# Token numbers of the first three experts by a matrix product, and their rows turned before the last shared product

## The chip, the cores and the metric

The kernel runs on one core of a Trainium2 chip: TensorE (matrix products), VectorE, ScalarE, GpSimd, SyncE and 16 DMA engines. The metric is the device time of one execution in microseconds (us). Before the change it is 1510.32 us, the median of 3 runs (1510.07 to 1510.35).

## The reference

One layer of a hybrid encoder on 544 tokens (512 of a prompt, 32 of a running stream), width 1024: a recurrent mixing part, then a shared MLP and a mixture of 64 experts, of which each token takes 8. The change touches the routing and the start of the experts. Cut to that (float32 throughout):

```
h1 = layer_norm(alpha * x + mix)                        # 544 x 1024
scores = sigmoid(h1 @ router_w)                         # 544 x 64
idx, gw = top 8 of the best 4 of 8 groups, gw normalised * 2.5
shared = (silu(h1 @ sh_w_gate) * (h1 @ sh_w_up)) @ sh_w_down
def one_block(rows, gates, e):                          # the tokens that chose expert e
    xb = h1_pad[rows]
    h = silu(xb @ w_gate[e]) * (xb @ w_up[e])           # 1024 -> 256
    return (h @ w_down[e]) * gates[:, None]
y = layer_norm(alpha * h1 + shared + sum over a token's 8 experts of one_block)
```

## The kernel before

The program has four stages, each with code for five engines that run in their own program order and meet at semaphores. There is no scheduler: the order on an engine is the order in the code. The change lies where the third stage (`mixing_stage`: output projection, first norm, routing, shared MLP) passes into the fourth part, `expert_stage`; `mixing_and_experts` emits both into one block.

**Routing.** The 544 tokens are five tiles, four of 128 tokens and one of 32, worked in the order `ORDER = (2, 3, 4, 0, 1)`. For each tile VectorE chooses 8 experts per token (`choose`), TensorE counts with a triangular matrix how many earlier tokens chose the same expert (`ranks`), and VectorE turns that into a slot number (`place`). GpSimd then scatters the tile's entries (token number, row, weight) with 8 indirect DMAs (L1958) into a slot table in device memory, 40 in all. When all 40 have landed it reads the first 128 slots of every expert back into SBUF (`mem.ids`, L1963), and with these token numbers gathers the rows of h1 of experts 0, 1 and 2 (L1433).

**Shared MLP.** TensorE ends the stage with five products `shared_down(i)` (L1677, 8 matmuls of 512 columns for 128 tokens), into bank pairs 4-5, 0-1, 4-5, 2-3, 4-5; VectorE adds each to the residual (`add_shared`, L1888) and SyncE stores it (L1582). `shared_down(2)` and `(4)` wait until the bank pair 4-5 was read. Between them VectorE makes the low halves of expert 0's weights (`split_first`, L2062); ScalarE makes the high halves (L2058). `list_extra` (L1895 to L1912) finds experts with more than 128 tokens.

**Experts.** Weights and rows are split into a high and a low part, and each product is three matmuls. For expert b TensorE does `up(b)` (24 matmuls, L2168 to L2170), `transpose_rows(b + 1)` (8, L2153), `down(b - 1)` (L2188) and `transpose_hidden(b)` (L2178). Ahead of `up(b)` stand the split of the rows (`read_rows` on ScalarE L2249, `split_rows` on VectorE L2304) and of the weights (`split(b, u)`, two halves, ScalarE L2240, VectorE L2295). In VectorE's order `split(1, 0)` and `split(1, 1)` stand ahead of `hidden` of expert 0 (L2322) and `split_rows(1)`. The split weights of expert 1 lie on SBUF that the mixing stage worked in (tiles of h1, entries of the slot table), so VectorE first waits for all residual stores. Expert 1's splits need no wait for the slot table of their own: they come after rows that were gathered with it.

Of the kernel before, what the change touches and what calls it, by code (L numbers as in the profile page):

```python
# [28 lines left out]
P = 128  # L29
# [25 lines left out]
RANKS = (TILES + 1) * P  # L55
EXTRA = T * TOPK // (P + 1) + 1
# [1420 lines left out]
def mixing_stage(nc, mem, dram, route, spent, ctx, work):  # L1477
# [35 lines left out]
    h1 = [take(D) for _ in range(TILES + 1)]  # L1513
    assert at <= n_work
# [15 lines left out]
    s_extra, s_extra_row, s_v = sem("extra_blocks"), sem("extra_blocks_rows"), sem("mix_vector_steps")  # L1530
    s_listed, s_ids, s_extra_listed = sem("entries_listed"), sem("slot_ids_loaded"), sem("extra_blocks_listed")
# [52 lines left out]
    def tensor(pe):  # L1584
# [102 lines left out]

        def extra_rows():
            pe.wait_ge(s_extra, 1)
            for i in range(2):  # L1690
                last = nc.tensor.matmul(mem.bank[7][0:1, 2 * P + P * i:3 * P + P * i], route.extra_col[:, i:i + 1],
                                        C("ident"), start=True, stop=True)
# [110 lines left out]
    def vector(dve, split_first):  # L1803
# [4 lines left out]
        steps.link(nc.vector.tensor_copy(entry.rearrange("p t j c -> p (t j c)"), C("entries")))  # L1808

# [42 lines left out]
        def place(i):  # L1852

            t, w = ORDER[i], tiles[ORDER[i]][2]
            dve.wait_ge(s_rank, i + 1)
            steps.link(nc.vector.tensor_tensor(
# [4 lines left out]
            dve.wait_ge(s_placed, i + 1)  # L1861

# [88 lines left out]
    def gpsimd(pool):  # L1951
        pool.sem_clear(spent)
        pool.wait_ge(mem.cleared, 16 * (TILES + 1))
        for i, t in enumerate(ORDER):
            w = tiles[t][2]
            pool.wait_ge(s_placed, i + 1)
# [8 lines left out]
        for t in range(TILES + 1):  # L1965
            pool.wait_ge(s_h1out[t], 16)
        pool.wait_ge(s_mix, 2 * DC)
# [4 lines left out]
    return dict(sync=sync, tensor=tensor, scalar=scalar, vector=vector, gpsimd=gpsimd, read=s_acc, stored=s_accout,  # L1972
                extra=s_extra_listed)


def expert_stage(nc, mem, dram, route, ctx, mixed):
# [47 lines left out]
    s_mixed_read, s_mixed_stored, s_extra_listed = mixed["read"], mixed["stored"], mixed["extra"]  # L2024

# [116 lines left out]

    def tensor(pe):
        def transpose_rows(b):
            if b == NE:
                return
            pe.wait_ge(s_rows[b % ROWS], 16 * (b // ROWS + 1))
            if b:
                pe.wait_ge(s_xlo, 2 * b)
# [497 lines left out]
```

## Time and profile before

| what | us |
|---|---|
| median of 3 timed runs | 1510.32 |
| the profiled execution, as timed | 1508.65 |
| its span in the profile | 1506.8 |
| TensorE busy in it | 1443.4 (96%) |
| VectorE busy | 981.8 (65%) |
| ScalarE busy | 622.8 (41%) |
| GpSimd busy | 342.2 (23%) |

The profile is of one execution; the time outside its span is 1508.65 - 1506.8 = 1.85 us. All times below are counted from the start of the span. The mixing stage's last products run from about 769 to 787 us, the experts from 793 to 1443 us. "PE" is TensorE, "PEld" its weight loads, "DVE" VectorE, "ACT" ScalarE, "POOL" GpSimd, "SP" SyncE; L12 is line 12 of the kernel. "PEclk" is the granted TensorE clock: 1.00 is 2.4 GHz, 0.50 is 1.2 GHz.

### The profile page before, as it was taken

Reading aid. Unit: us, or ns where it says so; the run is one execution under the profiler, and the core shown is the slowest. Engines: PE = TensorE matmul, PEld = TensorE weight load, DVE = VectorE, ACT = ScalarE, POOL = GpSimd, SP = SyncE. Lnnn points to the kernel's source line nnn. Section 1 sums busy time; section 2 is a strip of 40 time slices with the busy share of each in tenths; the row PEclk is TensorE's granted clock in tenths of the full one; section 3 lists DMA queues with packets and bytes.
Section 4 is the critical chain, followed back from the end, with each engine's and each line's share of the span. In section 5 each row is a group of like instructions: output and inputs, shape, how many; then the busy total and the mean of one; then the engine's idle time right before and its main releaser. Section 6 shows DMA issues by size and latency. Waiting matters only on the chain. (4 is left out here: it accounts for less than half of the span.)

```text
span 1506.8 us, 21066 instructions
## 1 busy us (share of the span) xinstructions
PE 1443.4 (96%) x8120; PEld 1148.9 (76%) x8120; DVE 981.8 (65%) x1767; ACT 622.8 (41%) x967; POOL 342.2 (23%) x219
## 2 busy tenths in 40 slices
PE   7999999999989988999999999999999999999967
PEld 5999999997988887788756667766776677666723
DVE  5648877518566676027877767776777667766638
ACT  3566333333424423001115555555555655565400
POOL 0000000003143230002452333333333333333200
PEclk9999999998999998999999999999999999999989
DMA  5212222210000001800628999999999999999667
GB/s 207 82 60 86 94 87 84 84 45 2 2 1 1 29 1 63 339 15 19 265 91 328 368 373 366 375 373 373 372 366 366 369 361 367 370 363 369 243 273 287
DMA packets 55641, 313.27 MB, mean 208 GB/s; under 512 B 15168, under 2 KB 16192, under 8 KB 36096
## 3 DMA queue, kind: packets, MB, share of 16 engines
q1 hardware_dynamic: 35792, 276.19, 48.5%
q0 software_dynamic: 19760, 35.89, 6.3%
q8 instruction: 56, 0.92, 0.2%
q14 instruction: 33, 0.27, 0.1%
HBM read 301.37 MB, written 42.12 MB: 228 GB/s over the span
## 5 line engine op out<-in xcount | busy, mean ns | idle before, releaser
L2104 POOL DMA_INDIRECT expert_rows<-lru,slot_ids x64 | 157.0, 2453 | 303.0 <-DVE lru L2311 296.4
L318 PE MATMUL bank<-x_hi,w_hi 128*128 128x274 f32 x768 | 223.8, 291 | 0.0
L320 PE MATMUL bank<-x_hi,w_lo 128*128 128x274 f32 x768 | 222.9, 290 | 0.0
L319 PE MATMUL bank<-x_lo,w_hi 128*128 128x274 f32 x768 | 221.9, 289 | 0.0
L2295 DVE TENSOR_TENSOR gate_up_lo<-wide,gate_up_hi 128x2048 fp32r<-128x2048 f32 x84 | 192.1, 2287 | 41.9 <-ACT gate_up_hi L2240 41.9
L2168 PE MATMUL bank<-gate_up_hi,rows_hi 128*128 128x512 f32 x512 | 206.7, 404 | 2.5 <-issue 1.5
L2169 PE MATMUL bank<-gate_up_lo,rows_hi 128*128 128x512 f32 x512 | 200.9, 392 | 0.0
L2170 PE MATMUL bank<-gate_up_hi,rows_lo 128*128 128x512 f32 x512 | 200.4, 391 | 0.0
L2240 ACT ACTIVATE gate_up_hi<-wide 128x2048 fp32r<-128x2048 f32 x84 | 161.1, 1919 | 0.0
L318 PEld LDWEIGHTS bank<-x_hi,w_hi 128*128 128x128 f32 x768 | 144.9, 189 | 0.8 <-issue 0.5
L319 PEld LDWEIGHTS bank<-x_lo,w_hi 128*128 128x128 f32 x768 | 145.0, 189 | 0.3
L320 PEld LDWEIGHTS bank<-x_hi,w_lo 128*128 128x128 f32 x768 | 145.0, 189 | 0.0
L2267 ACT ACTIVATE zt<-bank 128x256 f32<-128x256 f32 x64 | 24.7, 385 | 274.0 <-PE bank L2170 274.0
L2168 PEld LDWEIGHTS bank<-gate_up_hi,rows_hi 128*128 128x128 f32 x512 | 96.6, 189 | 21.8 <-issue 1.8
L2170 PEld LDWEIGHTS bank<-gate_up_hi,rows_lo 128*128 128x128 f32 x512 | 96.6, 189 | 21.4
L2169 PEld LDWEIGHTS bank<-gate_up_lo,rows_hi 128*128 128x128 f32 x512 | 96.8, 189 | 18.0
L2295 DVE TENSOR_TENSOR gate_up_lo<-kept_wide,gate_up_hi 128x2048 fp32r<-128x2048 f32 x42 | 96.0, 2287 | 21.1 <-ACT gate_up_hi L2240 20.0
L1433 POOL DMA_INDIRECT zt<-h_rows,slot_ids x64 | 66.2, 1034 | 132.4 <-PE bank L2153 124.6
L2304 DVE TENSOR_TENSOR rows_lo<-bank,rows_hi 128x512 fp32r<-128x512 f32 x128 | 82.6, 686 | 21.0 <-ACT rows_hi L2249 21.0
L502 DVE TENSOR_TENSOR w_lo<-w_out_first,w_hi 128x1024 fp32r<-128x1024 f32 x48 | 58.7, 1223 | 56.1 <-ACT w_hi L393 55.0
L2322 DVE TENSOR_TENSOR zt<-zt,bank 128x256 f32<-128x256 f32 x64 | 27.0, 421 | 101.8 <-ACT zt L2267 101.8
L1172 POOL TENSOR_TENSOR delta_work<-consts,decay 128x1024 f32<-128x1024 f32 (+1 forms) x5 | 8.4, 1672 | 340.0 <-POOLq L201 329.7
(334 smaller groups left out, 2593.0 us busy)
## 6 DMA issues: line engine op xcount, KB each, us to landing
wide<-in_w_exp SPq DMA_DIRECT2D x43, 2048.0 KB, 15.0
kept_wide<-in_w_exp SPq DMA_DIRECT2D x21, 2048.0 KB, 14.8
w_out_first<-in_w_in SPq DMA_DIRECT2D x48, 512.0 KB, 3.4
wide<-in_w_exp SPq DMA_DIRECT2D x22, 1024.0 KB, 13.3
w_out_first<-in_w_exp SPq DMA_DIRECT2D x21, 1024.0 KB, 13.5
kept_rows<-in_w_exp SPq DMA_DIRECT2D x21, 1024.0 KB, 13.4
expert_rows<-expert_rows SPq DMA_DIRECT2D x5, 1536.0 KB, 20.4
wide<-in_w_out SPq DMA_DIRECT2D x5, 1024.0 KB, 8.7
```

What stands on the lines that cost most here:

```text
L318: nc.tensor.matmul(out, wh[:, k, :], x_hi[:, k, at], start=(k == 0), stop=False)
L319: nc.tensor.matmul(out, wh[:, k, :], x_lo[:, k, at], start=False, stop=False)
L320: last = nc.tensor.matmul(out, wl[:, k, :], x_hi[:, k, at], start=False, stop=(k == DC - 1))
L502: nc.vector.tensor_tensor(w_lo[m % 2], w_raw[m % 2], w_hi[m % 2], ALU.subtract).then_inc(s_wlo, 1)
L1433: return pool.indirect_dma_start(out=into, out_offset=None, in_=dram["h1"], in_offset=bass.IndirectOffsetOnAxis(ap=index, axis=0), bounds_ ...
L2104: return pool.indirect_dma_start(out=dram["expert_rows"], out_offset=bass.IndirectOffsetOnAxis(ap=index, axis=0), in_=source, in_offset=No ...
L2168: nc.tensor.matmul(out, x_hi[i][:, k, :], w_hi[i][:, at], start=(k == 0), stop=False)
L2169: nc.tensor.matmul(out, x_hi[i][:, k, :], w_lo[i][:, at], start=False, stop=False)
L2170: last = nc.tensor.matmul(out, x_lo[i][:, k, :], w_hi[i][:, at], start=False, stop=(k == DC - 1))
L2240: nc.scalar.activation(half(w_hi[b % 2], u), half(w_gu[b % RAW], u), ACT.Copy).then_inc(s_whi, 1)
L2295: nc.vector.tensor_tensor(half(w_lo[b % 2], u), half(w_gu[b % RAW], u), half(w_hi[b % 2], u), ALU.subtract).then_inc(s_wlo, 1)
L2304: nc.vector.tensor_tensor(x_lo[b % 2][:, at, :], in_fours(mem.bank[h]), x_hi[b % 2][:, at, :], ALU.subtract).then_inc(s_xlo, 1)
```

## The change

- `place(i)` makes three more small VectorE results per tile: the rank of the tile's tokens in experts 0, 1 and 2 (`first_rank`, 128 x 3), and from it two copies of the slot number (`first_at`, for the lower and the upper 64 slots), negative where the expert was not chosen.
- `mark_first`: three VectorE comparisons of 128 x 640 elements that make a 0/1 table in bf16: which token stands in which of the 128 slots.
- `first_tokens`: 15 matmuls of 2 columns on TensorE, between `shared_down(0)` and `shared_down(1)`, that sum token numbers into slots; `list_first` turns the sums into token numbers.
- `list_extra` now stands behind `list_first`, and `shared_hidden(3)` ahead of both.
- GpSimd gathers the rows of experts 0 to 2 with these numbers, before it scatters the last tile's entries.
- `transpose_rows(0)` moves ahead of `shared_down(4)`, `split_rows(0)` ahead of `add_shared(4)`, and `transpose_rows(1)` into the middle of `up(0)`.
- ScalarE's and VectorE's `split(1, u)` wait for the slot table (`s_ids`), ScalarE's for the last `shared_down` too.

TensorE at the end of the mixing stage, from the last `shared_up` half on; `states` holds the shared down weights, `zt` the gathered rows, `mixing_work` the stage's tiles, `bank` a PSUM bank. Before:

```order
L1661 MATMUL bank<-mixing_work 128x256 x8
L1677 MATMUL bank<-states,mixing_work 128x512 x8
L1677 MATMUL bank<-states,mixing_work 32x512 x4
L1677 MATMUL bank<-states,mixing_work 128x512 x4
L1691 MATMUL bank<-consts,routing 1x128 x2
L1677 MATMUL bank<-states,mixing_work 128x512 x4
L2153 MATMUL bank<-consts,zt 128x128 x8
L2168 MATMUL bank<-gate_up_hi,rows_hi 128x512
```

Here the rows of expert 0 are turned (L2153) behind the last shared product. (The trace counts two matmuls for each L1677.) The same place after the change:

```order
L1669 MATMUL bank<-mixing_work 128x256 x8
L1685 MATMUL bank<-states,mixing_work 128x512 x4
L1701 MATMUL bank<-mixing_work 128x2 x15
L1685 MATMUL bank<-states,mixing_work 128x512 x4
L1685 MATMUL bank<-states,mixing_work 32x512 x4
L1685 MATMUL bank<-states,mixing_work 128x512 x4
L1710 MATMUL bank<-consts,routing 1x128 x2
L2206 MATMUL bank<-consts,zt 128x128 x8
L1685 MATMUL bank<-states,mixing_work 128x512 x4
L2235 MATMUL bank<-gate_up_hi,rows_hi 128x512
```

The 15 small products stand behind the first shared product, and the turn of expert 0's rows (now L2206) ahead of the last one. GpSimd at the end of the mixing stage (`slot_table` written by the scatters, `slot_ids` read back from it, `zt` the gathered rows), before:

```order
L2382 UNCONDITIONAL_BRANCH
L1952 ISA
L1958 DMA slot_table<-mixing_work 40960x4 x40
L1963 DMA slot_ids<-slot_table 128x256
L1433 DMA zt<-h_rows,slot_ids 128x1024 x6
L2104 DMA expert_rows<-lru,slot_ids 4352x1024
```

All 40 scatters, the read back, then gathers. After the change:

```order
L2443 UNCONDITIONAL_BRANCH
L2003 ISA
L2016 DMA slot_table<-mixing_work 40960x4 x32
L1434 DMA zt<-h_rows,mixing_work 128x1024 x3
L2016 DMA slot_table<-mixing_work 40960x4 x8
L2021 DMA slot_ids<-slot_table 128x256
L1434 DMA zt<-h_rows,slot_ids 128x1024 x3
L2158 DMA expert_rows<-lru,slot_ids 4352x1024
```

Three gathers moved in front of the last 8 scatters, and with these the read back stands behind three gathers.

The diff, cut to its core:

```diff
+        def first_tokens():
+            pe.wait_ge(s_first_hot, 1)
+            for e in range(ROWS):
+                for t in range(TILES + 1):
+                    last = nc.tensor.matmul(mem.bank[7][:, NE + 2 * e:NE + 2 * e + 2],
+                                            first_hot[:, e, 2 * t:2 * t + 2, :].rearrange("p c s -> p (c s)"),
+                                            token_parts[:, t, :], start=(t == 0), stop=(t == TILES))
+            last.then_inc(s_first_sum, 1)
...
         for i in range(TILES + 1):
             shared_down(i)
+            if i == 0:
+                first_tokens()
             if i == 3:
                 extra_rows()
+                pe.wait_ge(s_acc, 2)
+                turn_first_rows()
...
             dve.wait_ge(s_rank, i + 1)
+            steps.link(nc.vector.scalar_tensor_tensor(first_rank[0:w], mem.bank[7][0:w, 0:ROWS], 1.0,
+                                                      masked[0:w, 0:ROWS], ALU.add, ALU.mult))
+            for c in range(2):
+                nc.vector.tensor_scalar(first_at[0:w, :, 2 * t + c], first_rank[0:w], -1.0 - NE * c, None, ALU.add)\
+                    .then_inc(s_first_at, 1)
...
+        def mark_first():
+            dve.wait_ge(s_first_at, 2 * TILES + 2)
+            for e in range(ROWS):
+                last = nc.vector.tensor_tensor(
+                    first_hot[:, e], C("experts").unsqueeze(1).to_broadcast([P, 2 * (TILES + 1), NE]),
+                    first_at[:, e, :].unsqueeze(2).to_broadcast([P, 2 * (TILES + 1), NE]), ALU.is_equal)
+            last.then_inc(s_first_hot, 1)
+
+        def list_first():
+            dve.wait_ge(s_first_sum, 1)
+            sums = mem.bank[7][:, NE:NE + 2 * ROWS].rearrange("p (e c) -> p e c", c=2)
+            steps.link(nc.vector.tensor_scalar(first_rank, sums[:, :, 0], NO_TOKEN, None, ALU.add))
+            nc.vector.tensor_tensor(first_ids, first_rank, sums[:, :, 1], ALU.add).then_inc(s_first_ids, 1)
...
         place(4)
+        mark_first()
+        shared_hidden(3)
+        list_first()
         list_extra()
-        shared_hidden(3)
         for i in range(TILES + 1):
             add_shared(i)
             if i < TILES:
                 split_first(i)
+            if i == TILES - 1:
+                split_first_rows()
...
         for i, t in enumerate(ORDER):
             w = tiles[t][2]
+            if i == TILES:
+                for other in range(TILES + 1):
+                    pool.wait_ge(s_h1out[other], 16)
+                pool.wait_ge(s_mix, 2 * DC)
+                pool.wait_ge(s_first_ids, 1)
+                for b in range(ROWS):
+                    read_tokens(pool, dram, mem.rows[b], first_ids[:, b:b + 1]).then_inc(mem.rows_gathered[b], 16)
             pool.wait_ge(s_placed, i + 1)
...
         pool.wait_ge(s_ids, 16)
-        for b in range(ROWS):
-            read_tokens(pool, dram, mem.rows[b], route.ids[:, b, 0:1]).then_inc(mem.rows_gathered[b], 16)
...
         def up(b):
             i = b % 2
+            if b == 0:
+                pe.wait_ge(s_mixed_read, TILES)
...
+                if b == 0 and k == DC // 2:
+                    transpose_rows(1)
...
-        transpose_rows(0)
-        pe.wait_ge(s_mixed_read, TILES + 1)
         for b in range(NE):
             up(b)
-            transpose_rows(b + 1)
+            if b:
+                transpose_rows(b + 1)
+            else:
+                pe.wait_ge(s_mixed_read, TILES + 1)
...
         read_rows(0)
+        act.wait_ge(s_mixed_down, TILES + 1)
+        act.wait_ge(s_ids, 16)
         for u in range(2):
             split(1, u)
...
-        split_rows(0)
         dve.wait_ge(s_mixed_stored, 16 * (TILES + 1))
+        dve.wait_ge(s_ids, 16)
         for u in range(2):
             split(1, u)
```

## Rows read from the trace of the kernel before

**Rows 1.** Stretches: length, busy by engine (count), granted clock, DMA share, GB/s

```profile
812.00:1440.00 628.00, 625.54 (x2609) 436.78 (x2607) 442.13 (x433) 345.51 (x369) 216.04 (x121) 1.00 0.94 358
738.90:740.60 1.70, 0.01 (x1) 0.00 (x0) 1.60 (x4) 1.09 (x2) 0.52 (x1) 1.00 0.97 414
787.00:789.50 2.50, 0.22 (x1) 0.00 (x0) 1.67 (x4) 0.00 (x0) 1.75 (x2) 1.00 0.67 190
793.10:796.30 3.20, 3.16 (x8) 2.51 (x9) 2.08 (x1) 2.82 (x2) 0.34 (x1) 0.50 0.99 393
595.80:601.60 5.80, 5.80 (x12) 4.13 (x13) 4.96 (x20) 0.00 (x0) 0.00 (x0) 0.50 0.85 322
```

**Rows 2.** Timeline of PE: start, length, line, shapes, count, [idle before, releaser]

```profile
332.36 2.84 PE L776 MATMUL bank<-consts,w_out_first 128*128 128x1 f32 x24
...
740.62 4.19 PE L1661 MATMUL bank<-mixing_work 128*128 128x291 f32 x16 [1.71 <-DVE mixing_work L1869]
...
765.17 0.31 PE L1684 MATMUL bank<-chosen,ones_bf 128*128 128x64 bf16 x5
...
768.85 14.21 PE L1677 MATMUL bank<-states,mixing_work 128*128 128x512 f32 x32
782.99 0.60 PE L1691 MATMUL bank<-consts,routing 128*1 128x128 f32 x4
783.52 3.70 PE L1677 MATMUL bank<-states,mixing_work 128*128 128x512 f32 x8
789.72 1.97 PE L2153 MATMUL bank<-consts,zt 128*128 128x128 f32 x8 [2.50 <-DMA zt<-h_rows,slot_ids]
793.14 0.77 PE L2168 MATMUL bank<-gate_up_hi,rows_hi 128*128 128x512 f32 x1 [1.46 <-issue]
...
802.82 0.50 PE L2168 MATMUL bank<-gate_up_hi,rows_hi 128*128 128x512 f32 x1 [1.02 <-DVE rows_lo L2304]
...
808.40 1.03 PE L2153 MATMUL bank<-consts,zt 128*128 128x128 f32 x8
```

**Rows 3.** Timeline of DVE

```profile
720.28 0.69 DVE L1856 TENSOR_TENSOR mixing_work<-mixing_work,bank 128x512 f32<-128x512 f32 x1 [11.16 <-PE bank L1644]
...
761.89 0.69 DVE L1838 TENSOR_TENSOR mixing_work<-consts,mixing_work 128x512 f32<-128x512 f32 x1
...
768.01 0.23 DVE L1895 COPY routing<-bank 128x64 f32<-128x64 f32 x1
...
771.56 0.15 DVE L1912 TENSOR_SCALAR routing<-routing 128x1 f32<-128x1 f32 x1
...
772.49 1.28 DVE L1888 SCALAR_TENSOR_TENSOR mixing_work<-mixing_work,bank 128x512 f32<-128x512 f32 x2 [0.43 <-PE bank L1677]
...
777.12 1.22 DVE L2062 TENSOR_TENSOR gate_up_lo<-wide,gate_up_hi 128x1024 fp32r<-128x1024 f32 x1
...
794.22 4.49 DVE L2295 TENSOR_TENSOR gate_up_lo<-kept_wide,gate_up_hi 128x2048 fp32r<-128x2048 f32 x2 [1.18 <-DMA residual_rows<-mixing_work]
800.89 0.42 DVE L2322 TENSOR_TENSOR zt<-zt,bank 128x256 f32<-128x256 f32 x1 [2.18 <-ACT zt L2267]
```

**Rows 4.** Timeline of ACT

```profile
792.22 3.71 ACT L2240 ACTIVATE gate_up_hi<-kept_wide 128x2048 fp32r<-128x2048 f32 x2
```

**Rows 5.** Timeline of POOL

```profile
768.86 0.97 POOL L1958 DMA_INDIRECT slot_table<-mixing_work  x1 [0.30 <-issue]
...
777.33 1.85 POOL L1958 DMA_INDIRECT slot_table<-mixing_work  x1 [0.30 <-issue]
...
781.92 0.59 POOL L1963 DMA_DIRECT2D slot_ids<-slot_table  x1 [1.46 <-DMA slot_table<-mixing_work]
785.19 1.27 POOL L1433 DMA_INDIRECT zt<-h_rows,slot_ids  x1 [2.68 <-DMA slot_ids<-slot_table]
...
788.06 0.99 POOL L1433 DMA_INDIRECT zt<-h_rows,slot_ids  x1 [0.30 <-issue]
```

**Rows 6.** Residual stores (L1582): time from issue to landing

```profile
DMA to landing us min/median/max: 2.0/2.6/5.6
```

More of the change, by code:

```diff
@@ L55 @@
 RANKS = (TILES + 1) * P
+NO_TOKEN = 4096.0
 EXTRA = T * TOPK // (P + 1) + 1
@@ L1801, in scalar, with vector @@
             split_first(q)
-    def vector(dve, split_first):
+    def vector(dve, split_first, split_first_rows):
         steps = Steps(dve, s_v)
@@ L1808, in vector @@
         steps.link(nc.vector.tensor_copy(entry.rearrange("p t j c -> p (t j c)"), C("entries")))
+        nc.vector.tensor_copy(token_parts[:, :, 0], C("row").to_broadcast([P, TILES + 1]))
+        nc.vector.tensor_scalar(token_parts[:, :, 1], C("over"), -NO_TOKEN, None, ALU.add)
+        steps.link(nc.vector.memset(first_at, -NO_TOKEN))
         def choose(i):
@@ L1964, in gpsimd @@
             .then_inc(s_ids, 16)
-        for t in range(TILES + 1):
-            pool.wait_ge(s_h1out[t], 16)
-        pool.wait_ge(s_mix, 2 * DC)
         pool.wait_ge(s_ids, 16)
-        for b in range(ROWS):
-            read_tokens(pool, dram, mem.rows[b], route.ids[:, b, 0:1]).then_inc(mem.rows_gathered[b], 16)
     return dict(sync=sync, tensor=tensor, scalar=scalar, vector=vector, gpsimd=gpsimd, read=s_acc, stored=s_accout,
-                extra=s_extra_listed)
+                extra=s_extra_listed, ids=s_ids, down=s_dn)
 def expert_stage(nc, mem, dram, route, ctx, mixed):
@@ L2024, in expert_stage @@
     s_mixed_read, s_mixed_stored, s_extra_listed = mixed["read"], mixed["stored"], mixed["extra"]
+    s_mixed_down, s_ids = mixed["down"], mixed["ids"]
     def extra_count(engine):
@@ L2141, in gpsimd, with transpose_rows, split_rows @@
         extra_blocks(pool, extra, n_extra)
-    def tensor(pe):
[L2144 to L2149, printed above, removed]
-            for h in range(2):
-                for k in range(4):
-                    at = P * (4 * h + k)
-                    last = nc.tensor.transpose(mem.bank[h][:, P * k:P * k + P], rows[b % ROWS][:, at:at + P], C("ident"))
-                last.then_inc(s_xt, 1)
+    def transpose_rows(b):
+        if b == NE:
+            return
+        nc.tensor.wait_ge(s_rows[b % ROWS], 16 * (b // ROWS + 1))
+        if b:
+            nc.tensor.wait_ge(s_xlo, 2 * b)
+        for h in range(2):
+            for k in range(4):
+                at = P * (4 * h + k)
+                last = nc.tensor.transpose(mem.bank[h][:, P * k:P * k + P], rows[b % ROWS][:, at:at + P], C("ident"))
+            last.then_inc(s_xt, 1)
+    def split_rows(b):
+        if b >= NE:
+            return
+        for h in range(2):
+            nc.vector.wait_ge(s_xhi, 2 * b + h + 1)
+            at = slice(4 * h, 4 * h + 4)
+            nc.vector.tensor_tensor(x_lo[b % 2][:, at, :], in_fours(mem.bank[h]), x_hi[b % 2][:, at, :],
+                                    ALU.subtract).then_inc(s_xlo, 1)
+    def tensor(pe):
         def up(b):
             i = b % 2
+            if b == 0:
+                pe.wait_ge(s_mixed_read, TILES)
             out = mem.bank[2 + i][:, :]
@@ L2368, in _ @@
         def _(pe):
-            mixing["tensor"](pe)
+            mixing["tensor"](pe, experts["turn_first_rows"])
             experts["tensor"](pe)
@@ L2378, in _ @@
         def _(dve):
-            mixing["vector"](dve, experts["first_lo"])
+            mixing["vector"](dve, experts["first_lo"], experts["split_first_rows"])
             experts["vector"](dve)
```

21 lines of the change are left out of this document (11 added, 10 removed).

## The prediction

> **What bounds the kernel now.** I read the stretches first, to see which stages leave TensorE idle. From 812 to 1440 us it is busy 625.54 of 628 us at the full clock [rows 1]: the experts are bound by TensorE, and whatever shifts the first experts shifts the end by as much. So I use one mark, the end of `up(1)`, at 808.40 us where the next transposes begin [rows 2]. Next the timelines of TensorE, VectorE, ScalarE and GpSimd from 765 to 808 us. The last shared product ends at about 787.2 us. TensorE then waits 2.50 us for the gathered rows, turns them in 1.97, waits again for their split, and starts `up(0)` at 793.14 [rows 2]. The rows come late because of GpSimd: 32 scatters done, the last 8 start at 768.86, the read back at 781.92, the first gather at 785.19 [rows 5]. Meanwhile the granted clock falls: it is 1.00 from 787 to 789.5 us, where TensorE worked 0.22 us, and 0.50 from 793.1 to 796.3, 8 matmuls in 3.20 us [rows 1]. Last comes the second start: `up(1)` at 802.82 waits 1.02 us for VectorE [rows 2], which began expert 1's weight split at 794.22, when the last residual store had landed. That split takes 4.49 us, VectorE then idles 2.18, and from `hidden` at 800.89 to `up(1)` are 1.93 us [rows 3].
>
> **The change part by part.** The change removes the first wait, and I work out what the second start becomes.
>
> *Three small operations per tile.* The nearest row is 0.15 us (a 128 x 1 operation) [rows 3], so 0.45 us per tile; below nothing is excluded, since nothing is removed there. Tile 0 costs nothing, since VectorE idles 11.16 us ahead of the next placing at 720.28 [rows 3]. Tiles 1 and 2 stand ahead of the `normalise(4)` for which TensorE already waits 1.71 us at 740.62 [rows 2], so TensorE gets 0.9 later: `shared_down(0)` at 769.75 instead of 768.85. Tiles 3 and 4 make VectorE 1.8 later in all: `place(4)` ends at 769.8 instead of 768.01.
>
> *The marks.* Three comparisons of 640 elements; 512 elements take 0.69 [rows 3], so 0.86 each and 2.6 us, ending at 772.4. `shared_down(0)` hides that: four groups in 782.99 - 768.85 = 14.14 us make 3.53 each [rows 2], so it ends at 773.3. Without that cover the 2.6 us would hold TensorE.
>
> *15 matmuls of 2 columns.* Not in the trace. Five bf16 matmuls of 64 columns take 0.31, 24 float32 ones of 1 column 2.84 [rows 2]: 0.9 or 1.8 us. The weights are bf16, so I take 0.9: the sums stand at 774.2, and `list_first`, two operations, gives the token numbers at 774.6.
>
> *`list_extra` moved.* It takes 771.56 + 0.15 - 768.01 = 3.7 us [rows 3] and now runs from 774.6 to 778.3, ahead of the first `add_shared` (1.28), which ends at 779.6. `shared_down(1)` ends at 777.75 and `shared_down(2)` needs those banks: a new wait of 1.85 us on TensorE. Everything behind that wait (two products, the extra rows, the turn, the last product) is queued behind it. Then: `shared_down(2)` and `(3)` to 786.65, extra rows 0.55, turn of expert 0's rows 1.03 (as at 808.40 at the full clock [rows 2]), `shared_down(4)` 3.6: 791.85, against 787.2. The rows are long there: a gather takes 785.19 to 789.72 = 4.5 us [rows 2, 5], so gathers from 775.1 land at 779.6. The split of expert 0's rows falls beside `shared_down(4)` and costs nothing while that lasts; without it 1.5 us would show.
>
> *`up(0)`.* It starts at once, at the full clock: 808.40 - 802.82 = 5.58 us [rows 2], plus the turn of expert 1's rows within it, 1.03: free at 798.45. Before, the same work was done at about 801.25. Up to here the change gains 2.8 us.
>
> *The read back, now late.* With 0.5 us for launching, gathers start at 775.1; three take 788.06 + 0.99 + 0.30 - 785.19 = 4.16 [rows 5], so the last 8 scatters start at 779.3 instead of 768.86. Before they took 781.92 - 1.46 - 768.86 = 11.6 us. Two of them were long, one shown at 1.85 against 0.97, and each began inside a low split of VectorE, as 777.33 lies inside the one of 777.12 [rows 3, 5]. Without long ones the eight take 9.84. The four splits of expert 0 now all fall between 779 and 789 us, so none to four are held up, 0 to 3.5 us; I take 2.5 of them, 2.2 us, nearer the two of two seen: end at 791.3. Landing 1.46, read back 785.19 - 781.92 less the launch 2.77, and 0.5 for company: 796.0. The company is the last residual store and a 2 MB load of weights, both issued at about 793; a residual store takes 2.0 to 5.6 us [rows 6], so 0 to 3.6, and I take little, because the read back is issued first.
>
> The Trainium skill bears on the first of these: SBUF — State Buffer, Who interferes with whom, says that a VectorE instruction with two inputs in SBUF and a GpSimd instruction that reads SBUF exclude each other for the whole of it. The long scatter of 1.85 us agrees. By that rule all four splits hold a scatter and the sum below would be 1.3 us higher; if the row were chance, 2.2 lower. On the company the skill's DMA: Bandwidth & Descriptors, Queues, rings and completion order, says that a DMA engine takes its queues in turn, packet by packet; by that the read back is slowed, as the 5.6 us store was.
>
> *The second start.* ScalarE's split of expert 1 waits for the read back: first half 3.71 / 2 = 1.86 [rows 4], so VectorE's begins at 797.9, against 794.22. The last residual store is no later: added at 793.15, landed 2.6 later at 795.8 (at 5.6: 798.8, then 0.9 more for the end). Then 4.49 + 1.93: `up(1)` at 804.3, +1.5. Queued behind the wait on VectorE are `hidden` of expert 0 and the split of expert 1's rows, and TensorE's next two steps wait for both.
>
> *The clock.* TensorE now does nothing from 798.45 to `hidden` at 802.8, 4.3 us, then two transposes, then again waits about 1.5. That is longer than the wait at 787 after which the clock fell, and than the 1.70 us at 738.9 that it stood at 1.00 [rows 1]. Work at 0.50 lasted 3.2 us from 793.1 and 5.8 from 595.8 [rows 1]; half of it is lost, 1.6 to 2.9. I take 2.3 in `up(1)`.
>
> **Sum** at the end of `up(1)`: +1.5 + 2.3 = +3.8 us. The profiled execution took 1508.65 us (1506.8 of span), so 1512.45 by it; the median of the runs is 1510.32, 1.67 more, and the forecast in those terms is 1510.32 + 3.8 = 1514.1 us.
>
> **Rivals.**
>
> *Scatters go free.* Two in a row may be chance. Then the eight end at 789.1, the read back lands at 793.4 (no company), and the store at 795.8 decides in place of 793.4 + 1.86: `up(1)` at 802.2, -0.6, and with the clock's 2.3 the end is +1.7: 1512.0. For it: six of the eight took 0.97. Against: both long ones began in a split. The Trainium skill's SBUF — State Buffer, Who interferes with whom, speaks against it.
>
> *The clock stays up.* With `up(1)` between 802.2 and 804.3 that is -0.6 to +1.5, about 1510.8. For it: transposes stand within the idle. Against: every idle stretch of over 2.2 us that I looked at was followed by 0.50 [rows 1].
>
> *Not slower: the wait goes and nothing takes its place.* If the read back is in by about 792 (small sums cheaper, no scatter held) and the clock stays, TensorE's own path decides: 798.45 + 1.6 = 800.05, -2.8: 1507.5. The point from which this turns is a read back at 794.5, where `up(1)` starts as before. For it: 2.8 us are won up to there. Against: three gathers of 4.16 us stand ahead of the scatters, and the numbers come at 774.6, 5.7 us after the scatters used to start.
>
> *A second fall.* The wait at 740.62 grows from 1.71 to 2.2 us, between what left the clock up and what brought it down [rows 1]. A fall there costs 1.6 to 2.9 less some 0.8 of VectorE's slack, about 1.5 more: 1515.6. The same could befall the 1.85 us wait ahead of `shared_down(2)`.
>
> That the change fails to bring the rows in time is no rival: they land 7 us ahead of their use.
>
> **How the numbers follow.** Forecast 0.42 (1512.5 to 1516), second fall 0.18, free scatters 0.17, clock up 0.13, nothing in its place 0.10. 0.2% is 3.0 us, about what a measurement of this kernel tells from no change. Slower by more than that, over 1513.3: four fifths of the forecast's cases, nearly all of the second fall, a little of the free scatters, 0.53. Faster, under 1507.3: half of the last case, 0.05. Within: 0.42. For the range, the lower end leaves out the last case and a part of the clock's: 1509.6. The upper end adds to the forecast the four held scatters (1.3), a part of the company (1.2) and a second fall (1.5): 1518.0.
>
> **What would show it.** Right: `up(0)` at full clock without a gap behind `shared_down(4)`; a wait near 1.9 us ahead of `shared_down(2)` released by `add_shared`; the read back landing at 794 to 798; expert 1's high split starting with it; TensorE idle over 3 us ahead of `transpose_hidden(0)`, then PEclk 0.50 in `up(1)`. Wrong: a read back before 793, no idle ahead of `up(1)`, or a shift of `up(1)` that the later experts don't keep.

## The result, and the profile after

The changed kernel takes 1515.33 us (median of 9 runs, 1513.65 to 1523.19); the kernel before took 1507.93 us (median of 9, 1506.45 to 1511.06; the three runs of before the prediction are among them). The ratio is 1.0055, 95% interval 1.004 to 1.007: some 8.3 us slower by it, 7.4 by the two medians. Measured again later beside other kernels it was 1.0070 (1.0046 to 1.0095).

The profiled execution of the changed kernel took 1515.84 us with a span of 1514.0, against 1508.65 and 1506.8. The delta stage ahead of the change differs by some us from one execution to the next, so I set the two traces together at the first product of the mixing stage: 595.76 before, 593.24 after. The stretches between marks are then:

| us | before | after | difference |
|---|---|---|---|
| first mixing product to start of `shared_down(0)` | 173.09 | 175.05 | +1.96 |
| from there to start of `up(1)` | 33.97 | 39.59 | +5.62 |
| `up(1)` | 5.58 | 8.22 | +2.64 |
| end of `up(1)` to the end of the span | 698.40 | 697.90 | -0.50 |

The marks are these rows of TensorE's timeline. First the one of the kernel before that was not shown yet, then the changed kernel (columns: start, length, line, shapes, count, idle before and releaser).

```profile
595.76 7.13 PE L1595 MATMUL bank<-zt,w_out_first 128*128 128x291 f32 x16 [0.71 <-PEq L641]
```

```profile
593.24 6.75 PE L1603 MATMUL bank<-zt,w_out_first 128*128 128x291 f32 x16 [0.71 <-PEq L642]
...
738.38 5.88 PE L1669 MATMUL bank<-mixing_work 128*128 128x291 f32 x16 [2.03 <-DVE mixing_work L1916]
...
768.29 3.60 PE L1685 MATMUL bank<-states,mixing_work 128*128 128x512 f32 x8
771.73 0.52 PE L1701 MATMUL bank<-mixing_work 128*128 128x2 bf16 x15
772.10 3.68 PE L1685 MATMUL bank<-states,mixing_work 128*128 128x512 f32 x8
777.59 7.22 PE L1685 MATMUL bank<-states,mixing_work 128*32 128x512 f32 x16 [1.80 <-DVE mixing_work L1935]
784.74 0.60 PE L1710 MATMUL bank<-consts,routing 128*1 128x128 f32 x4
785.27 1.09 PE L2206 MATMUL bank<-consts,zt 128*128 128x128 f32 x8
786.20 3.60 PE L1685 MATMUL bank<-states,mixing_work 128*128 128x512 f32 x8
789.24 0.80 PE L2235 MATMUL bank<-gate_up_hi,rows_hi 128*128 128x512 f32 x1
...
806.77 0.66 PE L2245 MATMUL bank<-consts,zt 128*128 128x128 f32 x2 [10.61 <-DVE zt L2383]
807.88 0.80 PE L2235 MATMUL bank<-gate_up_hi,rows_hi 128*128 128x512 f32 x1 [0.45 <-DVE rows_lo L2215]
816.10 1.04 PE L2206 MATMUL bank<-consts,zt 128*128 128x128 f32 x8
```

The two waits of [rows 2] ahead of the first expert are gone: its rows are turned at 785.27 and `up(0)` follows `shared_down(4)` at 789.24 without a gap. In their place stands one of 10.61 us ahead of 806.77. The stretches say what the clock did meanwhile (columns as in [rows 1]):

```profile
738.40:741.80 3.40, 3.40 (x7) 2.47 (x8) 3.23 (x8) 0.00 (x0) 2.79 (x3) 0.51 1.04 443
796.00:799.90 3.90, 0.17 (x1) 0.00 (x0) 0.00 (x0) 0.14 (x1) 0.00 (x0) 1.00 0.76 324
799.90:806.70 6.80, 0.00 (x0) 0.00 (x0) 4.90 (x4) 6.80 (x7) 4.17 (x2) 0.50 0.23 57
806.70:813.40 6.70, 6.18 (x15) 4.70 (x16) 5.85 (x5) 1.61 (x1) 0.00 (x0) 0.50 0.86 311
820.00:1450.00 630.00, 625.28 (x2608) 436.64 (x2606) 441.74 (x433) 345.23 (x369) 214.76 (x122) 1.00 0.94 355
```

It was 1.00 through `up(0)` and the first 3.9 us of the idle, 0.50 from 799.9 on, and still 0.50 for 6.7 us after TensorE had work again. From 820 us on TensorE is as busy as before [rows 1], so nothing of the shift is caught up.

What TensorE waited for is read backwards through three engines. VectorE, then ScalarE, then GpSimd, then SyncE's weight load:

```profile
767.16 2.30 DVE L1898 TENSOR_TENSOR mixing_work<-consts,mixing_work 128x640 bf16<-128x640 f32 x3
...
777.36 1.22 DVE L2116 TENSOR_TENSOR gate_up_lo<-wide,gate_up_hi 128x1024 fp32r<-128x1024 f32 x1
...
779.69 1.22 DVE L2116 TENSOR_TENSOR gate_up_lo<-wide,gate_up_hi 128x1024 fp32r<-128x1024 f32 x1
...
782.42 1.21 DVE L2116 TENSOR_TENSOR gate_up_lo<-wide,gate_up_hi 128x1024 fp32r<-128x1024 f32 x1
...
786.05 1.22 DVE L2116 TENSOR_TENSOR gate_up_lo<-wide,gate_up_hi 128x1024 fp32r<-128x1024 f32 x1
...
801.80 4.49 DVE L2365 TENSOR_TENSOR gate_up_lo<-kept_wide,gate_up_hi 128x2048 fp32r<-128x2048 f32 x2 [10.29 <-ACT gate_up_hi L2308]
```

```profile
799.76 3.71 ACT L2308 ACTIVATE gate_up_hi<-kept_wide 128x2048 fp32r<-128x2048 f32 x2 [12.71 <-issue]
```

```profile
773.55 1.05 POOL L1434 DMA_INDIRECT zt<-h_rows,mixing_work  x1 [6.18 <-DVE mixing_work L1908]
...
777.50 1.97 POOL L2016 DMA_INDIRECT slot_table<-mixing_work  x1 [0.30 <-issue]
779.78 2.01 POOL L2016 DMA_INDIRECT slot_table<-mixing_work  x1 [0.31 <-issue]
782.09 1.21 POOL L2016 DMA_INDIRECT slot_table<-mixing_work  x1 [0.30 <-issue]
783.60 0.97 POOL L2016 DMA_INDIRECT slot_table<-mixing_work  x1 [0.30 <-issue]
...
786.16 1.96 POOL L2016 DMA_INDIRECT slot_table<-mixing_work  x1 [0.30 <-issue]
...
789.70 0.97 POOL L2016 DMA_INDIRECT slot_table<-mixing_work  x1 [0.30 <-issue]
792.09 0.60 POOL L2021 DMA_DIRECT2D slot_ids<-slot_table  x1 [1.42 <-DMA slot_table<-mixing_work]
800.49 1.06 POOL L1434 DMA_INDIRECT zt<-h_rows,slot_ids  x1 [7.81 <-DMA slot_ids<-slot_table]
```

```profile
791.88 0.33 SPq L2123 DMA_DIRECT2D wide<-in_w_exp  x1
```

VectorE's split of expert 1 began at 801.80 (794.22 before, [rows 3]), because ScalarE's high half began at 799.76 (792.22, [rows 4]). "issue" there stands for the semaphore of the read back, on which ScalarE's program waits. The read back was issued at 792.09 (781.92, [rows 5]) and its first reader on GpSimd went on at 800.49. SyncE had issued the 2 MB load of expert 3's weights 0.2 us ahead of it.

### The profile page after: what moved, and what is told of

Same layout as the page of the kernel before. It is cut to its first block and busy times, and to the rows that moved or that the text cites. A ratio compares the mean times of both kernels' runs of the same rounds, so it can differ in the third digit from the quotient of the medians.

```text
span 1514.0 us, 21124 instructions
## 1 busy us (share of the span) xinstructions
PE 1443.5 (95%) x8135; PEld 1149.1 (76%) x8135; DVE 984.9 (65%) x1790; ACT 622.5 (41%) x967; POOL 343.5 (23%) x219
## 5 line engine op out<-in xcount | busy, mean ns | idle before, releaser
L2308 ACT ACTIVATE gate_up_hi<-kept_wide 128x2048 fp32r<-128x2048 f32 x42 | 80.5, 1919 | 12.7 <-issue 12.7
```

The lines of the kernel that those rows point to most:

```text
L2308: nc.scalar.activation(half(w_hi[b % 2], u), half(w_gu[b % RAW], u), ACT.Copy).then_inc(s_whi, 1)
```

## The experiments

The theory: the read back of the slot table is late (GpSimd's order, scatters held by VectorE's splits) and slow (the weight load beside it); expert 1's split waits for it; the clock falls in the idle. Rivals: the read back is slow by itself; the loss is the work added in front; the last residual store would have held `up(1)` as long. All ratios are to the kernel before. `e0_changed_again` is the changed kernel as it is:

> The changed kernel itself, unaltered, beside the two that follow. Every theory: 1.0055 of the kernel before, as at first, so that the other ratios can be held against it; if it comes out under 1.003, the loss was smaller than first measured and the gains of the experiments are smaller by as much.

Measured: 1.0070 (1.0046 to 1.0095), 1519.28 us, the read back 7.4 us from issue to landing, 46.75 us from `shared_down(0)` to the end of `up(1)`. The loss is at least as large as at first.

**e1_hold_load**

```
             if RAW <= b + 2 < NE:
+                if b + 2 == RAW:
+                    sp.wait_ge(s_ids, 16)
                 sp.wait_ge(s_wlo, splits(b + 2 - RAW))
```

> The changed kernel, but SyncE issues the 2 MB load of expert 3's weights only once the slot table has been read back. Theory: the table's read back (issued at 792.1, landed 7.6 us later) was slow because that load had been issued 0.2 us before it, and everything up to the second expert's first product hangs on it. Then it lands within 2.8 to 3.5 us here (about 795.5), VectorE's first split of the second expert's weights begins near 796.5 instead of 801.8 (the fifth residual store, landing at 795 to 796, is late next), the second expert's first product near 802.5 instead of 807.9, the clock still falls in the idle, and the kernel takes about 1510.3 us (the changed kernel: 1515.3; the one before: 1507.9). Rival, the read back is slow by itself behind three gathers and eight scatters in GpSimd's queue: it lands after 6 us or more and the time stays at 1515. Rival, the loss is in the work added ahead of shared_down: the read back may land early, and the time still stays within 1 us of 1515.

Measured: 1511.02 us, 1.0017 (1.0002 to 1.0032). In the trace the read back's time from issue to landing, first of the changed kernel, then of this one:

```profile
DMA to landing us min/median/max: 7.6/7.6/7.6
```

```profile
DMA to landing us min/median/max: 2.9/2.9/2.9
```

And this kernel's split on VectorE and its second product on TensorE:

```profile
797.22 4.49 DVE L2367 TENSOR_TENSOR gate_up_lo<-kept_wide,gate_up_hi 128x2048 fp32r<-128x2048 f32 x2 [5.55 <-ACT gate_up_hi L2310]
```

```profile
803.30 0.79 PE L2237 MATMUL bank<-gate_up_hi,rows_hi 128*128 128x512 f32 x1 [0.44 <-DVE rows_lo L2217]
```

The same transfer, issued at 792.24 behind the same gathers and scatters, lands 4.7 us sooner when the load is held. Both rivals about it fall: it isn't slow by itself, and the time follows. The stretch from `shared_down(0)` to the end of `up(1)` is 42.17 us, 5.64 less than in the changed kernel. A read back that was issued before the load, with the load close behind, was not tried.

**e3_psum_in**

```
-        nc.vector.tensor_tensor(quarter(w_lo[0], q), quarter(w_gu[0], q), quarter(w_hi[0], q),
-                                ALU.subtract).then_inc(s_wlo, 1)
+        nc.vector.tensor_tensor(quarter(w_lo[0], q).rearrange("p (a b) -> p a b", b=NE),
+                                quarter(w_gu[0], q).rearrange("p (a b) -> p a b", b=NE),
+                                mem.bank[6][:, NE:2 * NE].unsqueeze(1).to_broadcast([P, W_GU // 4 // NE, NE]),
+                                ALU.subtract).then_inc(s_wlo, 1)
```

> The changed kernel, but VectorE's four low splits of the first expert subtract a small block of PSUM (the expert counts, repeated) instead of the high half in SBUF, so one of their two inputs is in SBUF instead of two; the low half of the first expert's weights is therefore not the reference's. Theory: the four slot scatters of 1.2 to 2.0 us are held by those splits, so all eight take about 0.97 us each, the read back is issued some 3 us earlier (about 789), ahead of the 2 MB load, lands within 3 us, and the second expert's first product begins near 802.5 (limited by the fifth residual store), 1510 us in all. Rival, the long scatters have another cause (the gathers that go through the same queue): they keep 1.2 to 2.0 us and the time stays at 1515.

Measured: 1507.92 us, 0.9998 (0.9981 to 1.0015). GpSimd's timeline, and the split beside the second row below:

```profile
774.46 1.03 POOL L2016 DMA_INDIRECT slot_table<-mixing_work  x1 [0.30 <-issue]
775.79 1.01 POOL L2016 DMA_INDIRECT slot_table<-mixing_work  x1 [0.31 <-issue]
777.11 0.97 POOL L2016 DMA_INDIRECT slot_table<-mixing_work  x1 [0.30 <-issue]
...
786.29 0.60 POOL L2021 DMA_DIRECT2D slot_ids<-slot_table  x1 [1.82 <-DMA slot_table<-mixing_work]
```

```profile
774.32 1.21 DVE L2116 TENSOR_TENSOR gate_up_lo<-wide,bank 128x1024 fp32r<-128x1024 f32 x1
```

All eight scatters take 0.97 to 1.03 us, beside splits that take as long as before. So the splits' second input in SBUF held them. The Trainium skill's SBUF — State Buffer, Who interferes with whom, says that a VectorE instruction with two inputs in SBUF contends with a GpSimd instruction that reads SBUF. The changed kernel's trace agrees: the four held scatters take 1.97, 2.01, 1.21 and 1.96 us, 3.3 more than four at 0.97. The one of 1.21 began ahead of its split (782.42) and ended within it, so it was not shut out for the whole of the split. The read back then starts ahead of the weight load (issued at 788.84) and lands in 2.2 us. The stretch is 39.56 us, 8.25 less than in the changed kernel, 7.1 of it in the start of `up(1)` and 1.2 in the clock; I had expected some 5 in all.

**e4_marks_only** keeps `mark_first`, `first_tokens`, `list_first` and the new place of `list_extra`, and takes back what uses the numbers (the cut shows the gathers):

```
-                for b in range(ROWS):
-                    read_tokens(pool, dram, mem.rows[b], first_ids[:, b:b + 1]).then_inc(mem.rows_gathered[b], 16)
...
         pool.wait_ge(s_ids, 16)
+        for b in range(ROWS):
+            read_tokens(pool, dram, mem.rows[b], route.ids[:, b, 0:1]).then_inc(mem.rows_gathered[b], 16)
```

> One part of the change alone: the marks, their 15 sums and the token numbers made of them, at the same places in VectorE's and TensorE's programs, but nothing reads the numbers: the gathers come from the slot table, and rows are turned and split where they were before. Theory: this work costs 0.3 us for each of five tiles, part of it hidden, up to 1.7 us where the clock falls in the longer wait near 738 us, and the wait of list_extra ahead of shared_down: 1.5 to 3.5 us over the kernel before, 1510.4 us. Rival, the added work is the whole loss: about 7 us over, 1515.

Measured: 1507.91 us, 0.9993 (0.9979 to 1.0006). The marks cost nothing that can be measured, less than I expected. The stretch from `shared_down(0)` to the end of `up(1)` is 37.69 us here, below the 39.55 of before: the added 1.84 us ahead of `shared_down(2)` only fill time in which TensorE waited for the gathered rows, and the clock stays at 1.00 through `up(0)`, which it did not before [rows 1]. The loss of the changed kernel therefore lies in what it does with the numbers, not in making them.

**e5_slots_clear** moves the table's entries, destinations and the token numbers behind the residual tiles, beyond the second expert's weights:

```
+    take(15360 - at)
     h1 = [take(D) for _ in range(TILES + 1)]
+    entry_f = take(TILES + 1, TOPK, 4)
...
         act.wait_ge(s_mixed_down, TILES + 1)
-        act.wait_ge(s_ids, 16)
...
         dve.wait_ge(s_mixed_stored, 16 * (TILES + 1))
-        dve.wait_ge(s_ids, 16)
```

> The changed kernel with another layout of the mixing stage's work space: the table's entries, their destinations and the token numbers stand where no half of the second expert's weights is written, so that its splits no longer wait for the slot table (the first scaled output row does instead), only for the shared products and the residual stores. Theory: the second expert's first product then hangs on the fifth residual store (landing at 795 to 796), begins near 802.3 instead of 807.9, with the clock still fallen, and the kernel takes about 1509.8 us. Rival, the residual stores or the weight load would have held it just as long: within 1 us of 1515.

Measured: 1509.18 us, 0.9995 (0.9978 to 1.0013). The read back is as slow as in the changed kernel (7.4 us), and it no longer matters. Expert 1's split waits for the next thing in line:

```profile
797.82 4.49 DVE L2367 TENSOR_TENSOR gate_up_lo<-kept_wide,gate_up_hi 128x2048 fp32r<-128x2048 f32 x2 [3.08 <-DMA residual_rows<-mixing_work]
```

The stretch is 40.82 us. `up(1)` begins 32.38 us after `shared_down(0)` (39.59 in the changed kernel) but still takes 8.44, with the clock at 0.50. So the residual store is the second wait in line and no equal of the first: the split starts 26.30 us after `shared_down(0)` with it, 33.51 with the table.

**e2_five_first**

```
             for j in range(TOPK):
+                if i == TILES and j == 5:
+                    ...
+                    for b in range(ROWS):
+                        read_tokens(pool, dram, mem.rows[b], first_ids[:, b:b + 1])...
```

> The changed kernel, but GpSimd issues five of the last tile's eight slot scatters before the three gathers and three behind them. Theory: the order on GpSimd's queue is one of the things that made the table late. It waits 6.2 us idle before the gathers in the changed kernel; with five scatters in that gap the last scatter ends near 784 instead of 790.7, the table is read back from about 786 on, ahead of the 2 MB load, and lands within 3 us; the fifth residual store (795 to 796) then decides, the second expert's first product begins near 802.3 instead of 807.9, and the kernel takes about 1509 us, 6 us under the changed one. Rival, the gathers that are then 0 to 1 us later hold up the turn of the first rows and with it shared_down(4) and the first expert's product: less is won, down to nothing, 1513 to 1515 us.

Measured: 1509.18 us, 1.0013 (0.9999 to 1.0026). The gathers start at 778.25, the read back at 790.49 and it lands in 3.2 us, ahead of the load at 795.83. VectorE's split waits 3.50 us for a residual store, as in e5; the stretch is 41.03 us. GpSimd idles 3.24 us ahead of the read back here, though its last scatter had taken only 1.21; GpSimd's program waits there for the scatters to land, and why they landed late is open.

**e6_last_tile_clear**

```
+    h1_slots = [take(D) for _ in range(TILES + 1)]
+    h1 = [h1_slots[ORDER.index(t)] for t in range(TILES + 1)]
...
-        dve.wait_ge(s_mixed_stored, 16 * (TILES + 1))
+        dve.wait_ge(s_mixed_stored[0], 16 * 3)
```

> The layout of e5, and the residual tiles laid in the order in which they are stored, so that the last two stand where the second expert's rows (not its weights) are written. VectorE's split of the second expert's weights then waits for the first three residual stores, ScalarE's copy of its rows for the fourth, VectorE's low rows for the fifth. Theory: the residual store was the wait behind the slot table. Without both, the split runs beside the first expert's product and the second product begins 2 to 3 us behind the end of the first, too soon for the clock to fall: from the start of shared_down(0) to the end of the second product 36 us, against 47.8 in the changed kernel, 40.8 in e5 and 39.6 in the kernel before; about 1504.5 us in all, 3 to 4 us under the kernel before. Rival, the 2 MB weight load or VectorE's own queue (its fifth addition, its splits) is as late as the store was: 40 us or more in that stretch and no gain over e5 (1509).

Measured: 1505.26 us, 0.9997 (0.9982 to 1.0012). VectorE and TensorE:

```profile
790.10 4.49 DVE L2371 TENSOR_TENSOR gate_up_lo<-kept_wide,gate_up_hi 128x2048 fp32r<-128x2048 f32 x2 [0.35 <-ACT gate_up_hi L2313]
```

```profile
796.81 0.50 PE L2240 MATMUL bank<-gate_up_hi,rows_hi 128*128 128x512 f32 x1 [0.92 <-DVE rows_lo L2220]
802.40 1.03 PE L2211 MATMUL bank<-consts,zt 128*128 128x128 f32 x8
```

With both waits gone the split runs beside `up(0)`, `up(1)` takes 5.59 us at the full clock and the stretch is 35.88 us, as expected. The total was not as expected: in the profile the time ahead of `shared_down(0)` is 175.19 us, 2.1 more than in the profile before (1.7 of it a fall of the clock near 737, discussed below), and the tail 0.8 longer, which leaves a gain of 0.8; the medians are 2.8 us apart, but the ratio of the runs side by side shows no gain.

**e7_extra_first** swaps two calls of VectorE:

```
-        list_first()
         list_extra()
+        list_first()
```

> As e6, and VectorE makes the list of extra blocks before the token numbers, as it stood ahead of the added steps in the kernel before, so that it runs while TensorE is still at shared_down(0) and (1). Theory: the wait of 1.8 us ahead of shared_down(2) in the changed kernel goes, the gathers stay early enough for the turn of the rows, and the time falls 1 to 1.8 us below e6, about 1503 us. Rival, the list delays shared_hidden or the token numbers so far that the turn of the first rows waits for its gather instead: no gain over e6.

Measured: 1505.67 us, 0.9983 (0.9969 to 0.9996). The wait ahead of `shared_down(2)` is gone and the stretch is 34.02 us, 1.86 less than in e6. But the slot table came back later still. The gathers, behind `list_extra` now, begin 6.31 us after `shared_down(0)` (5.26 in e6), the last scatter takes 2.74 us and lands 6.00 after its end (1.42 in e6), and the read back takes 5.6. Two 2 MB loads had been issued by then, at 795.48 and 799.97; that they delayed the scatter is not shown. With the table the fourth expert's rows were late:

```profile
804.59 0.60 POOL L2024 DMA_DIRECT2D slot_ids<-slot_table  x1 [6.00 <-DMA slot_table<-mixing_work]
```

```profile
819.94 1.09 PE L2211 MATMUL bank<-consts,zt 128*128 128x128 f32 x8 [2.03 <-DMA zt<-h_rows,slot_ids]
```

The runs show no clear gain over e6: its median is 1505.26, and the two intervals overlap.

**e8_norm_first** is e7 with `normalise(4)` ahead of `place(2)`:

```
         normalise(3)
-        place(2)
         normalise(4)
+        place(2)
```

> As e7, and VectorE normalises the last tile before it places the third, so that neither the placing (1.5 us before the change) nor the three small operations that the change adds to it stand ahead of the step that TensorE waits for near 738 us (2.03 us in the changed kernel, 1.71 in the one before). Theory: that wait goes or falls under 0.5 us and with it the clock's fall behind it (1.7 us where it happens); up to the start of shared_down(0) the kernel is 1.6 to 3.5 us shorter, about 1500.5 us in all. Rival, VectorE is the bound of that stretch, so the step comes back as a wait at the ranks or at the marks: the start of shared_down(0) does not move, 1503 us.

Measured: 1506.29 us, 0.9986 (0.9975 to 0.9998). The wait near 738 went, and half of it came back at the ranks, with a fall of the clock behind it (48 matmuls in 12.29 us, in the changed kernel 10.61):

```profile
754.95 0.26 PE L1655 MATMUL bank<-chosen,ones_bf 128*128 128x64 bf16 x3 [1.02 <-DVE chosen L1871]
755.07 12.29 PE L1672 MATMUL bank<-mixing_work 128*128 128x256 f32 x48
```

The stretch ahead of `shared_down(0)` is 173.85 us, where I expected 171.5 to 173.5: the rival, VectorE as the bound there, is about half right. The total misses what I expected, 1500.5, and there is no gain over e7. The stretch behind `shared_down(0)` shows the rest:

```profile
798.16 0.41 PE L2250 MATMUL bank<-consts,zt 128*128 128x128 f32 x2 [1.08 <-DVE zt L2390]
799.49 0.79 PE L2240 MATMUL bank<-gate_up_hi,rows_hi 128*128 128x512 f32 x1 [0.92 <-DVE rows_lo L2220]
```

`up(1)` starts as early as in e7 (28.46 us after `shared_down(0)`, there 28.44), but it takes 7.20 us, with the clock at 0.50 in its first 3.3. The same two waits, of 1.08 and 0.92 to 0.93 us, stand in e6, e7, e9 and e10, and there `up(1)` takes 5.57 to 5.59. So e6's "too soon for the clock to fall" held in four profiles of five.

**e9_both_early** is e7 with e2's order on GpSimd, and **e10_ranks_between** adds e8's swap and this to e9:

```
-        ranks(3)
-        shared_up(2, 0)
+        shared_up(2, 0, lambda: ranks(3))
...
             for k in range(DC):
+                if between and k == DC // 2:
+                    between()
```

> e7's layout and list order together with e2's order on GpSimd (five of the last eight scatters ahead of the gathers). In e7 the table was read back only at 804.6 and the fourth expert's rows, gathered from it, came 2.0 us late at TensorE (819.9); that is the table's wait again, one place later. Theory: with the five scatters early the table is back some 10 us sooner, that wait goes, the stretch from shared_down(0) to the end of the second product stays at 34 us, and the kernel takes 2 us less than e7, 0.9965 to 0.9975 of the kernel before. Rival, the gathers, now behind five scatters, hold the turn of the first rows: the stretch grows to 36 us or more and e7's 0.998 stays.

> e9, with e8's order on VectorE (the last tile normalised before the third is placed) and TensorE's ranks of the fourth tile moved between the two halves of a shared product, 1.9 us later, so that they don't wait as they did in e8 (1.02 us at 754, behind which the clock fell). Theory: both waits go, 2.03 us near 738 and the one at the ranks, and no fall stands behind either; up to the start of shared_down(0) it takes 170 to 171.5 us (175.1 in the changed kernel's profile, 173.1 in the one before), and the kernel takes 0.995 to 0.9965 of the kernel before. Rival, VectorE bounds that stretch: the time comes back as a wait at the marks' sums or ahead of shared_down(2), and the ratio is that of e9.

Measured: e9 1504.42 us, 0.9974 (0.9960 to 0.9989), as expected; the read back is issued at 789.76, lands in 2.2 us, and the wait for the fourth expert's rows is gone. e10 1504.10 us, 0.9965 (0.9950 to 0.9979). e10's waits of TensorE in this stretch, and its clock:

```profile
765.70 0.29 PE L1655 MATMUL bank<-chosen,ones_bf 128*128 128x64 bf16 x4 [0.78 <-DVE chosen L1872]
...
778.01 7.22 PE L1690 MATMUL bank<-states,mixing_work 128*32 128x512 f32 x16 [0.98 <-DVE mixing_work L1939]
```

```profile
736.00:770.00 34.00, 31.31 (x175) 26.09 (x174) 31.17 (x116) 4.06 (x10) 15.01 (x16) 1.00 0.59 233
```

No clock fall is left from 736 us to the end of `up(1)`. VectorE bounds part of the stretch (0.78 and 0.98 us come back), so `shared_down(0)` starts after 172.62 us instead of 170 to 171.5. Both are a little faster than the kernel before, by some 0.3%, and by about 0.8 to 1% than the changed one; between e9 and e10 no difference is shown. Taking the slot table and the residual stores off the second expert's path only made up the loss (e6, 0.9997); e9's gain came with the other orders of the list and the scatters as well. Whether the kernel before would gain as much from e6's layout was not tried.

All profiles side by side, in us, from the first mixing product as above:

| kernel | to `shared_down(0)` | to the end of `up(1)` | of it `up(1)` | ratio to before |
|---|---|---|---|---|
| before | 173.09 | 39.55 | 5.58 | 1 |
| changed | 175.05 | 47.81 | 8.22 | 1.0055 |
| changed again | 175.66 | 46.75 | 7.37 | 1.0070 |
| e1 load held | 175.20 | 42.17 | 7.31 | 1.0017 |
| e2 five scatters first | 174.60 | 41.03 | 7.98 | 1.0013 |
| e3 input in PSUM | 172.38 | 39.56 | 7.07 | 0.9998 |
| e4 marks only | 172.27 | 37.69 | 5.58 | 0.9993 |
| e5 slots clear | 175.20 | 40.82 | 8.44 | 0.9995 |
| e6 last tile clear | 175.19 | 35.88 | 5.59 | 0.9997 |
| e7 list first | 174.61 | 34.02 | 5.58 | 0.9983 |
| e8 normalise first | 173.85 | 35.66 | 7.20 | 0.9986 |
| e9 both early | 174.69 | 34.03 | 5.57 | 0.9974 |
| e10 ranks between | 172.62 | 35.07 | 5.58 | 0.9965 |

## Why the prediction was right or wrong

Slower was right, and 1515.33 lies within the range. The size was half: +3.8 us forecast, +8.3 by the ratio, +7.4 by the medians. That the time lies within the range is in part luck: 1509.6 to 1518.0 was built on 1510.32 and stands for a change of -0.7 to +7.7 us, but the median of before over all nine runs is 2.4 lower, and +8.3 is outside. Step by step, against the start of `shared_down(0)` where the prediction gave times:

- *Marks, sums, list.* 2.30 us of marks (2.6 forecast) begin 1.1 us ahead of `shared_down(0)` and end beside it, the 15 sums take 0.52 (0.9), the new wait ahead of `shared_down(2)` is 1.80 (1.85), released by `add_shared`. Right. None of that wait is lost where the rows are late anyway (e4); once nothing later holds `up(1)`, it is lost whole (e7 gains 1.86 us without it).
- *`up(0)`.* At once and at the full clock, 20.95 us after `shared_down(0)` (22.1). Right.
- *The last scatters.* From 777.50 to 790.67 they take 13.17 us, against 12.0: four of four splits held one, 3.3 us, not 2.5 of them and 2.2. The place and the mechanism were right (e3), the term 1.1 too small.
- *"0.5 for company."* This is the term that failed. From its issue at 792.09 to ScalarE's start at 799.76 are 7.67 us; the prediction gave 2.77 + 0.5. So the company cost 4.9 us, above even its upper bound of 3.6, which I had taken from the slowest residual store. e1 shows the cause: without the load the same transfer lands in 2.9 us. My reason for a small value, that the read back is issued first, was also wrong: the load stood 0.2 us ahead. The mechanism was named, and mis-sized by 4.4 us. So the read back landed at 799.7, outside the 794 to 798 that I had named as a sign of being right.
- *From ScalarE to `up(1)`.* 2.04 us to VectorE's split (1.86), 6.08 from there (6.42). Right.
- *The clock.* 2.64 us lost in `up(1)`, 1.79 in the second profile of the changed kernel, forecast 2.3 (1.6 to 2.9). Right. That e6, where `up(1)` comes 2 to 3 us behind `up(0)`, keeps 5.59 fits, but e8 after the same waits lost 1.6.
- *The residual store is no later.* Right as the second in line: without the table it lets VectorE go (e5, e2).

The trace of before held a warning on the company. The store of 5.6 us was the last of the five, issued at 788.6, and the 2 MB load followed it at 789.30 (its size and time to landing, then the load):

```profile
residual_rows<-mixing_work SPq DMA_DIRECT2D x1, 512.0 KB, 5.6
```

```profile
789.30 0.33 SPq L2069 DMA_DIRECT2D wide<-in_w_exp  x1
```

Being issued first had not kept it short; whether the load or the gathers beside it slowed it is not shown. The same store in the changed kernel, again 0.7 us ahead of the load, took 3.5, so the trace of before gave no sure price either.

In sum: the prediction's own times give +0.9 ahead of `shared_down(0)` and +2.9 from there to the end of `up(1)`; the profiles show +1.96 and +8.26. Of the 5.4 us missing in the second, the read back is 4.4, the scatters 1.1, the clock 0.3, and the rest of the chain gave back 0.5. The 1.1 missing in the first comes from the second fall, below.

Of the rivals, a second fall (0.18) happened beside the forecast: TensorE waited 2.03 us at 738.38, the clock stood at 0.51 behind it, and the 16 matmuls took 5.88 us instead of 4.19 [rows 2]. The same wait of 2.03 to 2.04 us stands in ten of the profiles; in eight the 16 matmuls took 5.73 to 7.21 us, in e3 and e4 they took 4.19. I had given that far too little. The stretch ahead of `shared_down(0)` begins with 16 matmuls whose length differs with where the clock rises in them: 7.13 us in the profile of before, 6.75 in the changed kernel's, 5.65 in e4's. Without them it is 165.96, 168.30 and 166.62 us. So the added work costs 0.7 (e4, no fall; forecast 0.9) and the fall 1.7. How often it falls in runs without a profile is not known, so its part of the median is not settled. The 1.80 us wait ahead of `shared_down(2)`, where I feared the same, left the clock up: the 16 matmuls behind it took 7.22 us, twice the 3.60 of eight. The other rivals fell: scatters did not go free, the clock did not stay up, and a wait did take the place of the old one.

## What to carry to other kernels

When a step is moved ahead in a queue, price what is now behind it at its new time: not only how much later it starts, but what else is issued at that moment. A small transfer that someone waits for should be issued clear of a large load, or its reader freed from it: here another layout of the work space (e6) brought the stretch to the end of `up(1)` down to 35.88 us, the orders of the queues alone to 41.03 (e2) and 42.17 (e1). In the times no difference between these three kernels is clear, since their intervals overlap. And once a wait is gone, look for the same late transfer one reader further on (e7).

## What the runs showed of the hardware

- A read back of 128 KB on GpSimd's queue takes 2.2 to 3.2 us from issue to landing with no weight load issued just ahead (before, e1 to e4, e9, e10), and 7.4 to 8.3 with a 2 MB load issued at most 0.3 us earlier on SyncE's queue (changed, again, e5, e6, e8), which itself lands in 8.4 in the changed kernel. The Trainium skill's DMA: Bandwidth & Descriptors, Queues, rings and completion order, has the engines take their queues in turn, packet by packet; the trace agrees that the small transfer is slowed, yet it ends nearly with the load (799.7 against 800.3 in the changed kernel), which is more than I read out of the rule.
- The clock came back late: TensorE had work from 806.77 in the changed kernel, and the granted clock was 0.50 until 813.4. What a fall took from `up(1)` did not follow the length of the wait ahead of it: 2.64 and 1.79 us behind 10.61 and 10.40 (changed, again), 1.49 behind 3.50 (e3), 2.86 behind 3.39 (e5).
- One and the same wait of 2.03 to 2.04 us near 738 left the clock up in two profiles (16 matmuls in 4.19 us) and was followed by a fall in eight (5.73 to 7.21).
